# LayerNorm's sums of squares in four partition groups, joined by an fp32 product

**Profiler page.** How to read it: one execution, slowest core, us unless ns; L and a number is a source line. 1 busy time by engine, 2 the same in 40 slices (tenths; PEclk the granted TensorE clock), 3 DMA queues, 4 the chain that set the end, 5 groups by cost and what they waited for, 6 DMA issues and landing times.

```text
span 2805.9 us, 51518 instructions; the slowest of 8 cores (2792.4 to 2805.9 us)
## 1 busy us (share of the span) xinstructions
PE 2719.5 (97%) x18484; PEld 1736.7 (62%) x18484; DVE 1455.3 (52%) x3254; ACT 926.4 (33%) x2005; POOL 516.0 (18%) x779
## 2 busy tenths in 40 slices
PE   6999999999999999999998989999999999999995
PEld 3655666666666666666665556666666666666663
DVE  0375457563555355435615744765535543563456
ACT  1575046330232033103635740653203310330136
POOL 2121064001000100001723011720010000000026
PEclk9999999999999999999999999999999999999998
DMA  9512824444443444344374246334443444434433
GB/s 160 110 31 57 207 44 79 81 83 81 82 76 58 81 74 72 69 87 75 68 208 60 47 130 123 61 76 71 81 82 74 72 69 88 69 67 73 80 62 126
DMA packets 79729, 238.02 MB, mean 85 GB/s; under 512 B 9288, under 2 KB 23888, under 8 KB 78928
## 3 DMA queue, kind: packets, MB, share of 16 engines
q0 software_dynamic: 61136, 190.23, 39.0%
q1 hardware_dynamic: 18336, 44.41, 4.7%
HBM read 405.99 MB, written 21.27 MB: 152 GB/s over the span
## 4 chain that ended last, share of the span: by engine, by line
PE 90%; DVE 2%; ACT 2%; issue 2%; DMA 2%; POOL 0%; DVEq 0%; POOLq 0%; ACTq 0%; SPq 0%
PE ps L757 56%; PE ps L814 22%; PE ps L793 4%; PE ps L802 4%; PE ps L772 1%; DMA X<-xg 1%; PE ps L926 1%; PE ps L851 1%; PE ps L832 1%; PE ps L876 1%; ACT xT L1055 0%; DMA vpo<-scr 0%; DMA slab<-w_in 0%; PE ps L882 0%; DVE xT L1335 0%
## 5 line engine op out<-in xcount | busy, mean ns | idle before, releaser
L757 PE MATMUL ps<-X,slab 128*128 128x386 bf16 (+3 forms) x10944 | 1680.5, 315 | 26.8 <-DMA slab<-w_in 12.9
L757 PEld LDWEIGHTS ps<-X,slab 128*128 128x128 bf16 x10944 | 1059.0, 97 | 631.4 <-issue 56.0
L814 PE MATMUL ps<-H,slab 128*128 128x384 bf16 (+1 forms) x4224 | 647.5, 313 | 0.0
L993 ACT ACTIVATE scr<-ps,fcw_s 128x384 f32<-128x384 f32 (+1 forms) x528 | 292.2, 554 | 1060.4 <-PE ps L757 1057.9
L814 PEld LDWEIGHTS ps<-H,slab 128*128 128x128 bf16 x4224 | 411.1, 97 | 223.4 <-issue 1.1
L1270 DVE SCALAR_TENSOR_TENSOR scr<-ps,fcw_s,scr 128x384 f32<-128x384 f32 (+1 forms) x528 | 308.0, 583 | 358.0 <-ACT scr L993 351.4
L1273 DVE SCALAR_TENSOR_TENSOR scr<-ps,fcw_s,scr 128x384 f32<-128x384 f32 (+1 forms) x528 | 308.9, 585 | 58.5 <-DVE scr L1270 4.6
L1406 POOL DMA_DIRECT2D slab<-w_up x88 | 47.3, 538 | 909.8 <-PE ps L757 678.1
L1280 DVE TENSOR_TENSOR H<-scr 128x384 bf16<-128x384 f32 (+1 forms) x264 | 141.8, 537 | 93.2 <-ACT scr L1011 63.5
L1021 ACT ACTIVATE scr<-xT 128x384 bf16<-128x384 f32 (+1 forms) x192 | 94.0, 494 | 209.2 <-DVE xT L1229 82.4
L1452 POOL TENSOR_TENSOR H<-H,xT 128x384 f32<-128x384 f32 (+1 forms) x168 | 147.1, 876 | 40.4 <-DVE xT L1248 11.9
(11 more groups left out here) (182 smaller groups left out, 1525.0 us busy)
## 6 DMA issues: line engine op xcount, KB each, us to landing
slab<-w_up POOLq DMA_DIRECT2D x176, 512.0 KB, 7.0
slab<-w_dn POOLq DMA_DIRECT2D x96, 384.0 KB, 5.7
slab<-w_in POOLq DMA_DIRECT2D x56, 512.0 KB, 10.8
slab<-w_o POOLq DMA_DIRECT2D x32, 512.0 KB, 7.7
xT<-xr SPq DMA_DIRECT2D x16, 531.0 KB, 13.4
xT<-spill SPq DMA_DIRECT2D x16, 531.0 KB, 10.5
slab<-w_dl POOLq DMA_DIRECT2D x16, 512.0 KB, 7.3
spill<-xT SPq DMA_DIRECT2D x2, 3072.0 KB, 19.8
```

The lines of the kernel that those rows point to most:

```text
L757: mm = e.matmul(PSB[s.bank][:, 0:n], lhsT=core.weights(s.slab, k, s.mcol * 128, 128), rhs=core.X(k, s.lo, s.hi), start=(k == 0), stop=(k = ...
L814: mm = e.matmul(PSB[s.bank][:, 0:n], lhsT=core.weights(s.slab, i, s.mcol * 128, 128), rhs=core.H(c, s.lo, s.hi), start=(i == 0), stop=(i = ...
L993: e.activation(out=M.scr[s.buf][:, 0:m], in_=PSB[s.bank][:, 0:m], func=AF.Copy, scale=core.fcw(l, PR0[s.b] + s.j + s.t * NPAIR, 0)).then_i ...
```

**Starting point.**

| What | Before |
|---|---|
| Time, median of 3 runs | 2807.68 us |
| Profiled execution: its time, its span | 2807.55 us, 2805.9 us |
| Spans of the 8 cores | 2792.4 to 2805.9 us |
| TensorE (PE) busy | 2719.5 us (97%) |
| VectorE (DVE) busy | 1455.3 us (52%) |
| ScalarE (ACT) busy | 926.4 us (33%) |
| GpSimd (POOL) busy | 516.0 us (18%) |
| Share of PE in the chain that ended last | 90% |
| Granted TensorE clock, slowest core | 0.991 |

**Reference program.**

```python
def _ln(x, g, b):
    xf = x.astype(jnp.float32)
    mu = jnp.mean(xf, -1, keepdims=True)
    var = jnp.mean(jnp.square(xf - mu), -1, keepdims=True)
    y = (xf - mu) * lax.rsqrt(var + LN_EPS) * g.astype(jnp.float32) + b.astype(jnp.float32)
    return y.astype(x.dtype)

def _layer(...):
    z = x @ w_in
    ...                      # window attention, short convolution, causal pooling
    mix = jnp.concatenate([a, c, pm], -1) @ w_o
    x = _ln(DEEPNORM_ALPHA * x + mix, ln1_g, ln1_b)
    ...                      # x @ w_up, convolution of width 3, gating
    x = _ln(DEEPNORM_ALPHA * x + f, ln2_g, ln2_b)
```

**Change tried.** The squares are added in batches of four chunks. Each chunk of a batch is multiplied by 32 columns of the constant matrix, and its sums go to its own 32 partitions of the bank. VectorE then copies the four partial sums to SBUF, one fp32 product adds them over the partitions, and VectorE scales by D/32 while it subtracts the squared mean. The square of the mean goes to the tile of the sums. GpSimd's chunk sums keep their place under the name `add`.

```diff
-            lag = []
+            lag, four = [], []
+
+            def squares(q, four=four, gi=gi, lo=lo, hi=hi):
+                step("ssm", l=l, t=which, j=4 * q, gi=gi, lo=lo, hi=hi, buf=tuple(four[4 * q:4 * q + 4]), free=bank_free.get(BS[gi]))
             for m in range(16):
...
-                buf_free[sq] = (K.sums, ("sq", l, which, gi, m))
-
-                def ssm(sq=sq, m=m, gi=gi, lo=lo, hi=hi):
-                    step("ssm", l=l, t=which, j=m, gi=gi, lo=lo, hi=hi, buf=sq, free=bank_free.get(BS[gi]), arg=kind)
-                lag.append(ssm)
+                buf_free[sq] = (K.sums, ("sq", l, which, gi, m // 4 * 4 + 3))
+
+                def add(m=m, gi=gi, lo=lo, hi=hi):
+                    step("add", l=l, t=which, j=m, gi=gi, lo=lo, hi=hi, arg=kind)
+                lag.append(add)
                 if len(lag) > 3:
                     lag.pop(0)()
+                four.append(sq)
+                if m > 4 and m % 4 == 1:
+                    squares(m // 4 - 1)
                 tick()
...
             if final and gi == ng - 1:
+                squares(3)
                 ln_stats(l, which, gi, lag, final)
             else:
-                def rest(lag=lag):
+                def rest(lag=lag, squares=squares):
+                    squares(3)
...
# tensor_program
-            w.wait_ge(K.aln, ("sq", l, s.t, s.gi, s.j))
-            e.matmul(PSB[BS[s.gi]][:, 0:n], lhsT=M.oned_b[:, :], rhs=M.scr[s.buf][:, :].bitcast(BF16)[:, 0:n],
-                     start=(s.j == 0), stop=(s.j == 15)).then_inc(*K.sums.did(("sq", l, s.t, s.gi, s.j)))
+            for i in range(4):
+                w.wait_ge(K.aln, ("sq", l, s.t, s.gi, s.j + i))
+            for i in range(4):
+                mm = e.matmul(PSB[BS[s.gi]][32 * i:32 * i + 32, 0:n], lhsT=M.oned_b[:, 0:32], rhs=M.scr[s.buf[i]][:, :].bitcast(BF16)[:, 0:n],
+                              start=(s.j == 0), stop=(s.j == 12))
+            mm.then_inc(*K.sums.did(("sq", l, s.t, s.gi, s.j + 3)))
         elif s.kind == "stats":
...
             e.matmul(PSB[BM[s.gi]][:, 0:n], lhsT=M.oned_f[:, :], rhs=core.sums(s.t, s.gi, n),
                      start=True, stop=True).then_inc(*K.sums.did(("mean", l, s.t, s.gi)))
+            w.wait_ge(K.vln, ("parts", l, s.t, s.gi))
+            e.matmul(PSB[BS[s.gi]][:, 0:n], lhsT=M.oned_f[:, :], rhs=core.rstd(s.t, s.gi, n),
+                     start=True, stop=True).then_inc(*K.sums.did(("total", l, s.t, s.gi)))
# scalar_program, stats
-            e.activation(out=rstd, in_=PSB[BM[s.gi]][:, 0:n], func=AF.Square).then_inc(*K.aln.did(("sm", *at)))
+            e.activation(out=core.sums(s.t, s.gi, n), in_=PSB[BM[s.gi]][:, 0:n], func=AF.Square).then_inc(*K.aln.did(("sm", *at)))
# vector_program, stats
             w.wait_ge(K.sums, ("sq", *at, 15))
+            e.tensor_copy(out=rstd, in_=PSB[BS[s.gi]][:, 0:n]).then_inc(*K.vln.did(("parts", *at)))
+            w.wait_ge(K.sums, ("total", *at))
             w.wait_ge(K.aln, ("sm", *at))
-            e.tensor_tensor(out=rstd, in0=PSB[BS[s.gi]][:, 0:n], in1=rstd, op=ALU.subtract).then_inc(*K.vln.did(("var", *at)))
+            e.scalar_tensor_tensor(out=rstd, in0=PSB[BS[s.gi]][:, 0:n], scalar=D / 32.0, in1=core.sums(s.t, s.gi, n),
+                                   op0=ALU.mult, op1=ALU.subtract).then_inc(*K.vln.did(("var", *at)))
```

More of the change, by code:

```diff
@@ L1442, in gpsimd_program @@
                                 op=ALU.mult).then_inc(*K.gwin.did((l, s.j, s.gi)))
-        elif s.kind == "ssm":
+        elif s.kind == "add":
             at = (l, s.t, s.gi)
```

**After the run.** New time over old: 1.0034, so close to no change.

The kernel with the change takes 1.0034 times the time of the one before (95% interval 1.0021 to 1.0047), which is 9.5 us of 2806.4.

The account below looks back on a forecast made before the run. TensorE, busy 97% of the span, was taken to bound the kernel. Squares -10, total's products +7, wait for the copy +11, wait for squares +1: +9 us, 2816 us, range 2804 to 2829.

Parts of the forecast that it names:

- The squares: Twelve LayerNorm groups: four overlapping products a batch, 0.40 us for 0.66 or 0.36 for 0.49, saving about 10 us.
- my 1 us: LayerNorm squares: waiting for four squares two tiles behind, not one three behind, adds perhaps 1 us.
- The product of the total: LayerNorm groups: twelve added fp32 products at 0.65 us, some shorter, add 7 us on TensorE.
- The wait for the copy: Between mean and total: TensorE idle 0.6 us in nine groups, 0.7 in the last, 2.6 twice in up projection; 11 us.

Follow-up runs that it names:

- the batches alone: Kernel with the change, minus the copy and the total's product, variance formed from the partial sums: 2805.6 and 2807.0 us, against 2804.4 before.

**Why the prediction was right.**

I had forecast 2816 us, 9 us more than before; the change cost 9.5 us (1.0034, 1.0021 to 1.0047). The main cause of the loss is what the new product for the total brings with it: TensorE, which is busy 97% of the span, works its queue in order and now stands between the mean's product and the total's until VectorE has copied the partial sums. That and the product cost more than the cheaper squares give. With the total's product placed one tile later and all else as in the change, the kernel took 1.0007 of the time before (0.9997 to 1.0018), and TensorE's wait for the copy on one core fell from 11.4 to 1.4 us. With the copy and the total alone and the old squares the kernel took 1.0044 (1.0026 to 1.0062).

**The squares.** I had taken four products on 32 result partitions each to run all at once, at 0.40 us a batch for 0.66, and a saving of 10 us less 1 us for waiting. A batch took 0.37 us (0.28 inside, 0.09 on entering it), and the saving on TensorE was 13.2 us in the mean of the cores. The overlap is real: with the four products of a batch on one group of partitions a batch took 0.75 us inside in place of 0.28, and the kernel 1.0089 of before. The Trainium skill, in "TensorEngine Tiling (Array Packing)", section "Tiling Modes", says that tiles work independently and that a change of tiling mode drains the engine; the trace agrees, with 0.09 us before a batch and 0.12 us behind it. Waiting for four squares at once would have cost more than my 1 us, since with the batches alone TensorE waited 10.0 us for ScalarE's squares on core 0 in place of 3.4 (4.9 in place of 4.2 on the odd cores). In the full change it was 5.8 us on core 0 and 1.7 us on the odd cores, probably as the stop at the total gives ScalarE time.

**The product of the total.** Forecast 7 us, measured 7.9 us on core 0. It was 0.72 us and not 0.65 where TensorE had stood idle ahead of it.

**The wait for the copy.** Forecast 11 us, measured 13.0 us on core 0: 0.8 to 1.2 us and not 0.6 in eight groups, 2.8 and 3.1 us and not 2.6 in the two that end in the up projection, nothing in one. I had read the waits from one core. On the odd cores, whose groups of columns are others, one of the two long waits was 5.5 us, at a place where TensorE had waited 4.4 us for an eviction before. The step that found it was to ask when VectorE, in its own order, comes to the statistics: in the kernel before it was at 441.90 us while TensorE had gone on from the mean at 439.83 us.

**What I left out or mis-sized.** Several terms nearly cancel. Behind idle times of 2.6 to 3.0 us in the up projection TensorE is granted only 1.2 GHz on seven of the eight cores, where the kernel before had 2.4 GHz: half clock for 5.1 us in the mean of the cores, so by estimate up to 2.6 us lost. The squares gained 13.2 us, 4 us more than I had put down. And part of the wait isn't new time: before, TensorE waited 5.1 us in the mean of the cores (3.4 us on core 0) for evictions a few tiles later, and after it is 0.2 us. The waits and products of mean and total cost 23.1 us in the mean of the cores, where I had put 18. That the sum came out within 1 us is therefore luck in part; the mechanism, and that the cost outweighs the gain, was right. These terms, with 0.9 us more of waiting in layer 1's attention, make some 8.5 us of the 11.0 us by which the mean of the spans grew. The rest isn't traced; outside the two places the cores also stood 3.9 us longer at the lower clock, which may be scatter. How little the sum over one stage says of the end is also seen with the batches alone: TensorE's LayerNorm time fell by 9.4 us, the mean of the spans by 3.0 us, and the slowest core's time not at all (2805.6 and 2807.0 us against 2804.4). The trace gives two reasons. On the slowest core TensorE stood idle for 7.8 us in layer 1's attention behind a transfer, in a stage that the change leaves alone; on core 0 of the same run it was 1.7 us. And on three cores a wait of 1.9 us for squares was followed by the lower clock. No run separates these shares.

**What to carry to other kernels.**

Where one engine bounds the kernel and works its queue in order, a new round trip (product, copy by another engine, product) costs the other engine's arrival time, and not only its instruction; read from the timeline when that engine comes to the same step in its own order. Put at least one tile of other work between the two products: here that took back 7.6 of 9.5 us. Products on few result partitions overlapped here when each went to its own group of partitions, and not on one group. Even so, the 13 us that 48 batches saved on TensorE didn't pay for joining the parts again: even with the total one tile later the kernel took 1.0007 of the time before and was not faster. And before a saving on one engine is put against the slowest core's time, look at what else makes that core the slowest: here a wait of 1.2 to 9.1 us on the even cores, behind a transfer, in a stage that the change leaves alone.

**What the runs showed of the hardware.**

- Four products of 128 rows, 32 result columns and 384 columns each, on four groups of 32 partitions of one PSUM bank, take 0.28 us to the next full product; on one group 0.75 us; four full ones 0.65 us. By estimate 0.21 us of a batch is the change of shape, 0.09 us ahead of it and 0.12 us behind.
- The weight load of 32 columns takes 93 ns, that of 128 columns 98 ns. The Trainium skill says in "TensorEngine Tiling (Array Packing)", section "Restrictions and Gotchas", that column tiling excludes the fast weight load; no lengthening by these loads is seen here, where the full product behind a batch starts 0.28 us after the batch does.
- After idle times of 2.6 to 3.0 us in the up projection TensorE fell from 2.4 to 1.2 GHz for 3.4 or 6.8 us, on seven of eight cores; on core 2 waits of 2.7 and 3.0 us were followed by no fall. A shorter wait can do it: with the batches alone, 1.87 us on core 2 was followed by a granted clock of 0.57 over the next 4 us, and the same wait on core 0 by none. With the total one tile later core 0 waited 0.9 us at most in the up projection, and its clock stayed at 2.4 GHz. The Trainium skill, in "TensorE: Matmul & The Clock Gate", section "Why this matters for your kernels", advises against long idle gaps between bursts of products because the clock falls behind them; the traces agree, and show it behind the 1.87 us too.
- A transfer from SBUF to an output in layer 1's attention held up the other engines on some cores: on core 0 of the kernel before, 7.27 us of GpSimd's idle time ended with it, and TensorE waited 7.9 us; on core 2, which runs the same steps, TensorE waited 1.2 us.
